# Layer A's attention: K and Q rows read once into the residual tile, four shared banks, map copies by GpSimd, another order in the slots

### What is the reference?

```python
q = rope(q).reshape(b, t, A_HEADS, 2, A_HEAD_DIM)      # 8 heads, 2 maps, 64
k_all = k if c_ak is None else jnp.concatenate([c_ak[i], k], axis=1)
s = jnp.einsum('bqhmd,bkhmd->bhmqk', q, k) * (A_HEAD_DIM ** -0.5)
mask = (k_pos[None, :] // CHUNK) <= (q_pos[:, None] // CHUNK)
p = jax.nn.softmax(jnp.where(mask, s, NEG), axis=-1)
w = p[:, :, 0] - lam * p[:, :, 1]
o = jnp.einsum('bhqk,bkhe->bqhe', w, v)
mix = (rmsnorm(o, subln_a) * (1 - lam_init)).reshape(b, t, A_V) @ w_o_a
h = h + mix
h = h + sq_relu_mlp(rmsnorm(h, norm_mlp), w_up, w_down)
```

### What was edited?

K and Q of a pair are read once each, 128 wide, into the residual tile `h` (two slots of it for K, two for Q, and others for the new rows). The first loads are issued at the end of the projection, the later ones a pair or more ahead. A unit turns four 128 x 128 blocks with both maps in the two halves of the partitions; ScalarE and VectorE make the high and low parts half by half, and GpSimd copies K's parts into the other half. The residual is read again in the next stage. Four banks replace three and the single output bank; both outputs go through shared banks. The order on TensorE, ScalarE and VectorE changes within a slot, copies of keys and probabilities move between ScalarE and VectorE, and the output diagonals are chosen by four matmuls on 32 rows in place of eight on 128.

```diff
 # projection, SyncE, at its end
+                for k in range(2):
+                    sp.wait_ge(s_st[k], 16 * 2 * RT)
+                (qp, qs), (kp, ks) = pieces[0][3][:2], pieces[2][3][:2]
+                for i, v in enumerate((kp, qp)):
+                    sp.dma_start(core.h[:, 2 * i, :].rearrange("p (t e) -> p t e", e=P),
+                                 v[0:SEQ, 0:P].rearrange("(t p) e -> p t e", p=P)).then_inc(core.s_nat[i][0], 16)
+                for i, v in enumerate((qs, ks)):
+                    sp.dma_start(core.h[:, 4 + i, :], v).then_inc(core.s_new, 16)
 # output projection and MLP
+            def load_h(r):
+                sp.dma_start(h[:, r, :], rows_in(r)).then_inc(s_h[r], 16)
+            if rows_in:
+                load_h(0)
             for r in range(2, RT):
                 load_row(r)
                 if r + 2 < 2 * PARTS:
                     load_w(r + 2)
+                if rows_in:
+                    load_h(r - 1)
+            if rows_in:
+                load_h(RT - 1)
...
+                if rows_in and p == 0:
+                    dve.wait_ge(s_h[r], 16)
 # attention
-TR_BANKS = 3
+TR_BANKS = 4
...
-            def load_kq(p, keys):
-                v = (k_rows if keys else q_rows)[0:SEQ, p * P:(p + 1) * P].rearrange("(t p) e -> p t e", p=P)
-                for m in range(2):
-                    for dup in range(2):
-                        sp.dma_start(kst[:, :, m, dup, :], v[:, :, m * 64:m * 64 + 64]).then_inc(s_kq, 16)
+            def load_kq(p, x):
+                if p >= 2:
+                    b, n = use["kq", p - 2, 2 * x + 1]
+                    sp.wait_ge(s_fill[b], n + 1)
+                v = (k_rows, q_rows)[x][0:SEQ, p * P:(p + 1) * P].rearrange("(t p) e -> p t e", p=P)
+                sp.dma_start(nat[x][p % 2], v).then_inc(s_nat[x][p % 2], 16)
...
+            def dup(p, j):                                 # GpSimd
+                _, cols = kq_parts(j)
+                i, c = use["kq", p, j]
...
+                for x, tile in enumerate((khi, klo)):
+                    for m in range(2):
...
+                        rows, other = slice(64 * m, 64 * m + 64), slice(64 - 64 * m, 128 - 64 * m)
+                        pool.tensor_copy(tile[other, p % 2, m, cols], tile[rows, p % 2, m, cols].bitcast(F32)).then_inc(s_dup, 1)
+            dup(0, 0)
+            dup(0, 1)
             diagonal(0)
             for n in range(SLOTS):
+                if n % 4 < 2 and n // 4 + 1 < PAIRS:
+                    dup(n // 4 + 1, n % 4)
...
 # TensorE: the first scores of a pair
+                    pe.wait_ge(s_dup, 8 * (p + 1))
 # TensorE: a slot
+                scores(n, 0, 0)
                 if n:
                     weights(n - 1, 0)
-                scores(n, 0, 0)
+                scores(n, 1, 0)
                 if n:
                     weights(n - 1, 1)
-                scores(n, 1, 0)
-                decode_front(d)
+                if d % 4 == 0 and d >= 8:
+                    select(d // 4 - 2)
+                keys(d, 0)
...
                 keys(d, 1)
+                if n // 4 + 1 < PAIRS:
+                    kq_unit(n // 4 + 1, n % 4)
                 decode_probs(d)
-                if n // 4 + 1 < PAIRS:
-                    kq_unit(n // 4 + 1, 2 * (n % 4))
-                    kq_unit(n // 4 + 1, 2 * (n % 4) + 1)
-                decode_back(d)
+                step_values(d)
+                pair_scores(d)
 # ScalarE: a slot
                     for x in range(len(key_groups(n - 1, 0))):
                         weights_out(act, copy, n - 1, 0, x)
+                    weights_out(act, copy, n - 1, 1, 0)
                 exp(n, 0, 0)
-                if n:
-                    weights_out(act, copy, n - 1, 1, 0)
+                if d < 32:
+                    keys_out(act, copy, d // 4, 2 * (d % 4), 0)
                 exp(n, 1, 0)
...
                 exp(n, 0, 1)
+                if d < 32:
+                    keys_out(act, copy, d // 4, 2 * (d % 4) + 1, 1)
+                probs_copy(d)
+                if n // 4 + 1 < PAIRS:
+                    kq_high(n // 4 + 1, n % 4)
                 exp(n, 1, 1)
 # TensorE: the choice of the output diagonals
-                for g in range(2):
-                    out, filled = take(("sel", b, g))
-                    for j in range(4):
-                        c0 = C_SELA + j * 16
-                        ins = pe.matmul(out[0:16, j, :], core.const[:, c0:c0 + 16], obd[:, g, :], start=True, stop=True)
-                    ins.then_inc(filled, 1)
+                out, filled = take(("sel", b))
+                for j in range(4):
+                    rows, c0 = slice(32 * j, 32 * j + 32), C_SELA + j * 16
+                    ins = pe.matmul(out[rows, 0:2, :].rearrange("p a b -> p (a b)"), core.const[rows, c0:c0 + 32],
+                                    obd[rows].rearrange("p a b -> p (a b)"), start=True, stop=True, skip_group_check=True)
+                ins.then_inc(filled, 1)
```

More of the change, by code:

```diff
@@ L178, in project_phase @@
             s_row, s_gc = [sem(f"row{r}") for r in range(RT)], sem("gain_columns")
+            core.s_nat = [[sem(f"{x}_rows{i}") for i in range(2)] for x in "kq"]
+            core.s_new = sem("new_rows")
             s_xn, s_tp, s_hi, s_lo, s_sq, s_ms, s_iv, s_rt, s_rot = (
@@ L550, in post_phase @@
         s_y = [sem("y0"), sem("y1")]
+        s_h = [sem(f"h{r}") for r in range(RT)] if rows_in else None
         block = ctx.enter_context(nc.Block())
@@ L1793, in bank_uses @@
 def bank_uses(fox):
-    uses = [("kq", 0, j) for j in range(8)] + [("new", x, g) for x in range(2) for g in range(2)]
+    uses = [("kq", 0, j) for j in range(4)] + [("new", x, g) for x in range(2) for g in range(2)]
     def turned(n, kind, m):
@@ L1809, in selected @@
     def selected(d):
-        return [("sel", d // 4 - 2, g) for g in range(2)] if d % 4 == 0 and d >= 8 else []
+        return [("sel", d // 4 - 2)] if d % 4 == 0 and d >= 8 else []
     for n in range(SLOTS):
@@ L1816, in bank_uses @@
             uses += turned(n - 1, 1, 0)
-        uses += selected(d) + keys(d, 0) + ([("O", n - 1)] if n else []) + keys(d, 1) + probs(d)
+        uses += selected(d)
+        uses += keys(d, 0)
+        if n:
+            uses.append(("O", n - 1, 0))
+            uses.append(("O", n - 1, 1))
+        uses += keys(d, 1)
         if n // 4 + 1 < PAIRS:
-            uses += [("kq", n // 4 + 1, 2 * (n % 4) + x) for x in range(2)]
+            uses.append(("kq", n // 4 + 1, n % 4))
+        uses += probs(d)
         uses += scored(d)
@@ L1822, in bank_uses @@
             uses += selected(e) + keys(e, 0) + keys(e, 1) + probs(e) + scored(e)
-    uses += turned(SLOTS - 1, 0, 0) + turned(SLOTS - 1, 1, 0) + [("O", SLOTS - 1)]
-    uses += [("sel", 7, g) for g in range(2)]
+    uses += turned(SLOTS - 1, 0, 0) + turned(SLOTS - 1, 1, 0) + [("O", SLOTS - 1, kind) for kind in range(2)]
+    uses += [("sel", 7)]
     return {key: (i % TR_BANKS, i // TR_BANKS) for i, key in enumerate(uses)}
@@ L1836, in fused_attention @@
         sb, ps, sem = scope(core, ctx, tag)
-        QT, KR, VR = SEQ // P, 3, 3
+        QT, KR, VR = SEQ // P, 4, 4
         use = bank_uses(False)
-        kst = sb("kq_dup", [P, QT, 2, 2, 64])
+        nat = [[core.h[:, 2 * x + i, :].rearrange("p (t e) -> p t e", e=P) for i in range(2)] for x in range(2)]
+        new, vn = core.h[:, 4:6, :], core.h[:, 6, :]
         vr = sb("v_rows", [P, 2, QT, P])
@@ L1866, in fused_attention @@
         s_s, s_nm, s_e, s_w = ([sem(f"{x}{i}") for i in range(KINDS)] for x in ("s", "nm", "exp", "w"))
-        s_pv, s_oe = sem("pv"), sem("oe")
         s_od = [sem(f"od{i}") for i in range(4)]
-        s_kq, s_vd, s_kh, s_f, s_c = sem("kqd"), [sem("vd0"), sem("vd1")], sem("kh"), sem("fac"), sem("c")
+        s_nat, s_new = core.s_nat, core.s_new
+        s_vd, s_kh, s_kl, s_dup, s_f, s_c = [sem("vd0"), sem("vd1")], sem("kh"), sem("kl"), sem("dup"), sem("fac"), sem("c")
         s_kd, s_cvd = [sem(f"kd{i}") for i in range(KR)], [sem(f"cvd{i}") for i in range(VR)]
-        s_new, s_vn, s_qb, s_mx, s_dnm, s_de, s_cf, s_dv, s_do, s_ost = (
-            sem(x) for x in ("new", "vn", "qdiag", "mx", "dnm", "dexp", "coef", "dv", "do", "ost"))
+        s_vn, s_qb, s_mx, s_dnm, s_de, s_cf, s_dv, s_do, s_ost = (
+            sem(x) for x in ("vn", "qdiag", "mx", "dnm", "dexp", "coef", "dv", "do", "ost"))
         block = ctx.enter_context(nc.Block())
@@ L1903, in load_k @@
                     sp.wait_ge(s_fill[b], n + 1)
-                elif i >= 1:
-                    b, n = use["new", i - 1, 1]
-                    sp.wait_ge(s_fill[b], n + 1)
                 sp.dma_start(kc[:, i % KR, :], k_cache[i]).then_inc(s_kd[i % KR], 16)
@@ L1915, in load_cv @@
                 sp.dma_start(vc[:, i % VR, :], v_cache[i]).then_inc(s_cvd[i % VR], 16)
-            load_kq(0, True)
-            sp.dma_start(kc[:, 1, :], q_rows[SEQ:ROWS, :]).then_inc(s_new, 16)
```

(153 more changed lines are left out.)

49 lines of the change are left out of this document (28 added, 21 removed).

### What does the profiler show before the change?

One profiled execution on the slowest core, in us unless ns is written; L12 is line 12 of the kernel. 1 busy time (PEld: TensorE's weight loads), 2 busy tenths in 40 slices (PEclk: granted clock), 3 DMA queues, 4 the chain that ended last, 5 costly groups with the idle time before them and its releaser, 6 DMA issues. The chain is left out here.

```text
span 3735.7 us, 57000 instructions
## 1 busy us (share of the span) xinstructions
PE 3418.7 (92%) x22410; PEld 2954.8 (79%) x22410; DVE 1674.4 (45%) x2774; ACT 1087.2 (29%) x2070; POOL 510.1 (14%) x252
## 2 busy tenths in 40 slices
PE   8997888869999999998799888959979999999998
PEld 6885777758899999997688767746657899999997
DVE  5422666655444444444211266634422444444445
ACT  3001665643211222112100066633322221222112
POOL 2110000011111111110211100000002111111110
PEclk9998999989999999999889989979989999999999
DMA  4224666632011111110212244337753011111111
GB/s 155 91 83 143 208 208 211 201 117 91 26 42 45 45 38 41 45 45 0 86 60 93 66 93 90 68 82 258 274 200 105 26 45 45 45 34 45 45 51 51
DMA packets 287608, 345.30 MB, mean 92 GB/s; under 512 B 158208, under 2 KB 207392, under 8 KB 287456
## 3 DMA queue, kind: packets, MB, share of 16 engines
q1 hardware_dynamic: 266592, 304.51, 26.7%
q10 hardware_dynamic: 17424, 29.97, 2.2%
q0 software_dynamic: 3456, 8.92, 0.8%
HBM read 299.36 MB, written 43.98 MB: 92 GB/s over the span
## 5 line engine op out<-in xcount | busy, mean ns | idle before, releaser
L879 DVE SCALAR_TENSOR_TENSOR h_rows<-m_dn,m_factor,h_rows 128x512 f32<-128x512 f32 x576 | 429.0, 751 | 311.7 <-PE m_dn L146 311.7
L144 PE MATMUL m_dn<-m_wa,m_wb 128*128 128x512 f32 x1152 | 449.2, 390 | 0.5
L146 PE MATMUL m_dn<-m_wa,m_wb 128*128 128x512 f32 x1152 | 448.9, 390 | 0.0
L145 PE MATMUL m_dn<-m_wa,m_wb 128*128 128x512 f32 x1152 | 448.8, 390 | 0.0
L863 DVE TENSOR_TENSOR m_rows<-m_rows 128x384 f32<-128x384 f32 x192 | 165.6, 862 | 455.3 <-ACT m_rows L754 455.3
L144 PE MATMUL m_up<-b_xt_hi,m_wa 128*128 128x384 f32 x768 | 258.4, 336 | 7.4 <-DVE m_wb L869 4.5
L144 PE MATMUL m_up<-c_xt_hi,m_wa 128*128 128x384 f32 x768 | 257.8, 336 | 7.4 <-DVE m_wb L869 4.5
L145 PE MATMUL m_up<-b_xt_lo,m_wa 128*128 128x384 f32 x768 | 258.1, 336 | 0.0
L146 PE MATMUL m_up<-b_xt_hi,m_wa 128*128 128x384 f32 x768 | 258.0, 336 | 0.0
L146 PE MATMUL m_up<-c_xt_hi,m_wa 128*128 128x384 f32 x768 | 257.3, 335 | 0.0
L145 PE MATMUL m_up<-c_xt_lo,m_wa 128*128 128x384 f32 x768 | 257.2, 335 | 0.0
(11 more groups left out here) (320 smaller groups left out, 6833.8 us busy)
## 6 DMA issues: line engine op xcount, KB each, us to landing
fa_k_tiles<-in_cache_a_k SPq DMA_DIRECT2D x64, 512.0 KB, 4.6
fa_v_tiles<-in_cache_a_v SPq DMA_DIRECT2D x64, 512.0 KB, 4.5
m_up_raw<-in_w_up SPq DMA_DIRECT2D x32, 1024.0 KB, 5.6
m_dn_raw<-in_w_down SPq DMA_DIRECT2D x32, 1024.0 KB, 4.9
db_k_tiles<-in_cache_b_k SPq DMA_DIRECT2D x64, 512.0 KB, 5.2
db_v_tiles<-in_cache_b_v SPq DMA_DIRECT2D x64, 512.0 KB, 4.7
qkv_w_raw<-in_w_qkv_a SPq DMA_DIRECT2D x24, 512.0 KB, 3.9
m_rows<-o_scratch SPq DMA_DIRECT2D x18, 512.0 KB, 3.9
```

The source lines that it names most:

```text
L144: pe.matmul(out, lh, rh, start=start, stop=False)
L145: pe.matmul(out, lh, rl, start=False, stop=False)
L146: return pe.matmul(out, ll, rh, start=False, stop=stop)
L879: dve.scalar_tensor_tensor(hc, dns[n % 3], r2[:, r:r + 1], hc, ALU.mult, ALU.add).then_inc(s_de, 1)
```

### How long did it take before?

| what | value |
|---|---|
| time, median of 3 runs | 3738.29 us (3734.74 to 3738.33) |
| the profiled execution | 3737.38 us, span 3735.7 us |
| busy over the span | PE 92%, DVE 45%, ACT 29%, POOL 14% |
| 460 to 560 us (layer A's attention): PE busy, clock | 88.11 us of 100, 0.98 |
| the same: DVE, ACT, POOL busy | 68.21, 60.90, 9.77 us |
| the same: DMA share, rate | 0.71, 211 GB/s |
| 560 to 660 us: PE, DVE, ACT busy | 87.79, 67.68, 60.87 us of 100 |

### Did it help?

The edit saved 2.4% of the run time.

The changed kernel takes 3649.32 us (median of 4 runs, 3638.10 to 3651.96) against 3737.93 us before: ratio 0.9759, 95% interval 0.9737 to 0.9781.

The account below looks back on a forecast made before the run. TensorE was taken to bound layer A's attention, so removed work and idle time both shorten it: 17 + 8 + 10 + 12 - 4 = 43 us, 3738 to 3695 us, between 3666 and 3722.

Parts of the forecast that it names:

- The idle time in the slots: Ahead of K's and Q's transposes: half the units, a fourth bank and early rows remove about 10 of 29.9 us idle.
- The order as a danger only: ScalarE's first exponential behind the small tile's weights copy: 1.5 us in each of 32 slots, 48 us, giving 3743 us.
- TensorE's work: Layer A's attention: half of K's and Q's transposes go, about 17 us, and half the output diagonals' matmuls, 8 us.
- The start: Start of the attention stage: first scores near 340 instead of 351.83, behind eight GpSimd copies, a gain of 12 us.
- The residual read again: Next stage: nine residual loads of 512 KB queue ahead of the rows, charged as a loss of 4 us.

### Why was the prediction wrong?

The direction was right, and 43 us was forecast where 89 us came. The main cause of the gain is the order in the slots, above all where ScalarE and VectorE copy keys and probabilities: with the order of all three engines put back the kernel took 3684.95 us, 35.6 us more than changed, and with ScalarE's and VectorE's order alone put back 3677.84 us.

"The slots" are the attention's 32 slots, from the first scores to its last matmul: 458.0 us before, 376.8 after. Of these 81.2 us the old order, three shared banks and doubled transposes give back 66.4 us together (40.6, 6.4 and 11.4 us each alone), and the choice of the output diagonals is 10.3 us. Outside the slots an earlier start gained 16.7 us, and the next stage is 5.2 us longer.

- **The idle time in the slots: the step that failed.** I took 10 us off the 29.9 us of idle time that stood ahead of K's and Q's transposes, by half the units, a fourth bank and early rows. TensorE's idle time in the slots fell by 43.6 us (63.6 to 20.0). Two things were wrong in that step. It looked at one group of instructions, where the same key copies held up the probabilities' transposes and the decode scores too; and it put the wait down to the number of units and banks. With three shared banks in place of four the slots took 6.4 us more; with twice the transposes of K and Q the idle time didn't rise at all (17.8 us). With the old order alone it was 55.6 us. The larger part of the wait is made by the queue in which the copy stands: ScalarE copied keys behind the last exponential of the slot, and that waits for scores, maximum and the exponential before it. TensorE's waits for key copies fell from 29.8 to 9.8 us. The trace alone could have said so: at 573.30 us of the kernel before the key copies begin just as the small tile's exponential ends, and TensorE stands until 573.95.
- **The order as a danger only.** The new order entered the forecast as the way to a loss of 48 us, by the first exponential standing behind the copy of the small tile's weights. Around 562 us of the changed kernel's trace that exponential waits 0.71 us for its maximum, and the copy is done before. In all the slots TensorE's scores waited 1.7 us for the big tile's exponentials. The order was the largest term of the gain.
- **TensorE's work.** I counted 17 us for half of K's and Q's transposes and 8 us for the choice of the output diagonals, 25 us. The transposes' group fell from 33.6 to 16.8 us in the slots, as counted. Of that 13.5 us are their number (the kernel with the transposes doubled was busy 370.4 us against 356.9); four more blocks behind four others add 0.44 us and not 0.60. The diagonals gave 10.3 us (15.4 to 5.1). But busy time fell by 37.6 us. The other 13.8 us are the same instructions taking less time; over the slots the granted clock was 0.99 after and 0.97 before. The decode scores fell from 37.7 to 34.3 us. One place shows a lower clock behind idle time: in the kernel before, TensorE was busy 2.21 us of the 4.50 us from 571.5 on, and from 577.4 to 579.4 us the clock granted was 0.50, the lower level of 1.2 GHz; 16 decode scores took 1.94 us there and 1.05 us in the changed kernel's slot. Not every wait shows it: with the old order put back TensorE was busy 0.09 us of the 1.70 us from 578.8 on, and the clock granted behind it was 1.00. Nor does the busy time follow the idle time alone: with the old order 35.6 us of idle time came back, and only 4.9 us of busy time.
- **The start: right way, too small, and with another last wait.** I put the first scores 12 us earlier, behind eight copies by GpSimd that could take up to 10 us; they came 16.7 us earlier. The copies took 5.4 us: one of four times the width took about 0.67 us against 0.32 us, twice the time. They ended at 334.14, ahead of TensorE's last transposes of the new rows at 334.37, which had waited for VectorE's low part of Q, and the first scores followed these at 335.13.
- **The residual read again: near.** 4 us were charged for it, and the stage that reads it is 5.2 us longer; the reading was not undone alone.

The Trainium skill, in "Perfetto Trace Analysis", section "Matmul Optimizations", advises to make use of all eight PSUM banks. Here the eight are in use before and after. With three shared ones and a bank kept for one output the slots took 6.4 us more, where K's and Q's transposes had to change their place too; with the old order in which the banks are filled and emptied they took 40.6 us more.

The Trainium skill, in "PSUM — Partial Sum Buffer", section "Engine vs sequencer instructions", says that the queues of ScalarE, VectorE and GpSimd are strictly first in, first out. The trace agrees: ScalarE's key copies ran after the exponential ahead of them, with the bank they read filled for 0.7 us (the key transposes ended at 572.62, the copies began at 573.30).

What stays open: the early rows were not undone by themselves, and 4.5 us of the slots are left for them and for all else. What the moves of the copies are worth one by one, ahead of an exponential or to the other engine, was not separated; with ScalarE's and VectorE's old order 20.7 us of TensorE's idle time were put down to key copies by ScalarE and 16.2 us to VectorE's low parts of K and Q. How the 13.8 us of quicker instructions divide between the clock and closer pipelining was not separated either.

### What carries over to other kernels?

When TensorE waits for a bank in a ring of fixed order, look at what stands ahead of the copy in the queue of the engine that empties it: the order of ScalarE and VectorE, with copies moved ahead of an exponential or to the other engine, was worth more here (32.5 us of the slots) than a bank more (6.4 us) or half the transposes (11.4 us). Add up the idle time of the whole stage by who ends it, not only that ahead of the instructions that the change removes, and read a change of order as a term of the sum. Where the granted clock of the stage is below 1, part of the busy time may go too: here 13.8 us beside the work removed, though it did not follow the idle time alone.

### What was not expected of the hardware?

Matmuls on 32 rows and 32 columns seem to have run beside each other. The last choice of diagonals after and, below it, before (timeline):

```profile
711.32 0.63 PE L2180 MATMUL fa_turn<-fa_o_diag,const_sb 32*32 32x256 f32 x8
```

```profile
807.94 1.92 PE L2149 MATMUL fa_turn<-fa_o_diag,const_sb 128*16 128x128 f32 x16
```

A matmul of the program shows as two here. One of the new ones is listed with 386 ns and one of the old with 273 ns, yet eight take 0.63 us and the old sixteen 1.92 us: I had counted half for this, and a third was left. The columns of the rows add up to as many (8 of 256, 16 of 128), and the granted clock was 1.00 in both stretches (711.3 to 712.0 and 807.9 to 809.9). The Trainium skill, in "TensorEngine Tiling (Array Packing)", section "Key Properties", says that tiles of the array can load and multiply in parallel; the row of 0.63 us for eight agrees.
